# Latent attention: output products as paired column tiles, one step behind

**Profile.** How to read it: one execution, slowest core, us unless ns; L and a number is a source line. 1 busy time by engine, 2 the same in 40 slices (tenths; PEclk the granted TensorE clock), 3 DMA queues, 4 the chain that set the end, 5 groups by cost and what they waited for, 6 DMA issues and landing times. The chain is left out here.

```text
span 3706.6 us, 53269 instructions
## 1 busy us (share of the span) xinstructions
PE 3503.6 (95%) x18029; PEld 2720.1 (73%) x18029; DVE 2317.6 (63%) x3670; ACT 1879.1 (51%) x3151; POOL 443.7 (12%) x499
## 2 busy tenths in 40 slices
PE   8998889899999979998999999999998989999988
PEld 7885658588888735686888886678886767788766
DVE  3226876699988756548998885852235745303376
ACT  3115652388888610115888885331357623215574
POOL 0000002021111130001111112300001300000032
PEclk9999999899999999999999999999999999999999
DMA  6533224499999785446999997542322244323232
GB/s 243 218 142 104 72 87 166 145 392 383 375 374 376 289 309 209 144 153 240 380 379 376 376 372 281 191 174 84 118 63 88 99 146 144 127 91 103 64 109 79
DMA packets 413215, 766.13 MB, mean 207 GB/s; under 512 B 107609, under 2 KB 162545, under 8 KB 411000
## 3 DMA queue, kind: packets, MB, share of 16 engines
q1 hardware_dynamic: 390008, 711.93, 53.8%
q0 software_dynamic: 22752, 50.93, 3.7%
q10 hardware_dynamic: 288, 1.05, 0.1%
HBM read 643.00 MB, written 152.72 MB: 215 GB/s over the span
## 5 line engine op out<-in xcount | busy, mean ns | idle before, releaser
L249 DVE TENSOR_TENSOR experts_gate_lo<-weights_gate,experts_gate_hi 128x1024 fp32r<-128x1024 f32 x256 | 302.7, 1222 | 84.3 <-ACT experts_gate_hi L245 83.8
L245 ACT CAST experts_gate_hi<-weights_gate 128x1024 fp32r<-128x1024 f32 x256 | 257.5, 1056 | 130.5 <-DMA weights_gate<-in_moe_w_gate_dram 95.3
L249 DVE TENSOR_TENSOR experts_down_lo<-weights_down,experts_down_hi 128x1024 fp32r<-128x1024 f32 x256 | 296.2, 1220 | 27.9 <-ACT experts_down_hi L245 27.8
L249 DVE TENSOR_TENSOR experts_up_lo<-weights_up,experts_up_hi 128x1024 fp32r<-128x1024 f32 x256 | 296.0, 1219 | 0.3
L314 PE MATMUL project_acc<-project_wh,project_hh 128*128 128x512 f32 (+2 forms) x768 | 287.2, 374 | 0.0
L316 PE MATMUL project_acc<-project_wh,project_hl 128*128 128x512 f32 (+2 forms) x768 | 282.9, 368 | 0.0
L315 PE MATMUL project_acc<-project_wl,project_hh 128*128 128x512 f32 (+2 forms) x768 | 282.5, 368 | 0.0
L245 ACT CAST experts_up_hi<-weights_up 128x1024 fp32r<-128x1024 f32 x256 | 257.3, 1057 | 13.6 <-DMA weights_up<-in_moe_w_up_dram 10.9
L245 ACT CAST experts_down_hi<-weights_down 128x1024 fp32r<-128x1024 f32 x256 | 254.6, 1053 | 8.4 <-DMA weights_down<-in_moe_w_down_dram 8.4
L2658 ACT COPY project_row<-project_acc 128x512 f32<-128x512 f32 (+2 forms) x96 | 52.0, 542 | 365.9 <-PE project_acc L316 365.9
L314 PE MATMUL experts_gp<-experts_gate_hi,experts_xh 128*128 128x512 f32 x512 | 201.7, 394 | 12.9 <-DVE experts_xl L249 12.4
(11 more groups left out here) (532 smaller groups left out, 8285.3 us busy)
## 6 DMA issues: line engine op xcount, KB each, us to landing
weights_gate<-in_moe_w_gate_dram SPq DMA_DIRECT2D x256, 512.0 KB
weights_up<-in_moe_w_up_dram SPq DMA_DIRECT2D x256, 512.0 KB, 13.4
weights_down<-in_moe_w_down_dram SPq DMA_DIRECT2D x256, 512.0 KB, 11.0
scratch_y<-qkv_zero SPq DMA_DIRECT2D x48, 512.0 KB
pool_shared<-in_ada_w_dram SPq DMA_DIRECT2D x16, 1536.0 KB, 6.7
scratch_proj<-project_row SPq DMA_DIRECT2D x64, 256.0 KB, 2.0
head_store<-in_attn_w_qkv_dram SPq DMA_DIRECT2D x48, 256.0 KB, 3.6
scratch_qkv<-qkv_row SPq DMA_DIRECT2D x48, 256.0 KB, 2.0
```

The lines of the kernel that those rows point to most:

```text
L245: return act.copy(hi, src)
L249: return dve.tensor_tensor(lo, src, hi.bitcast(F32), ALU.subtract)
```

**Old kernel.**

| what | value |
|---|---|
| median of 3 runs | 3708.84 us (3706.74 to 3711.43) |
| the profiled execution's own time | 3708.37 us |
| its span | 3706.6 us |
| PE busy over the span | 3503.6 us (95%) |
| DVE, ACT busy over the span | 2317.6 (63%), 1879.1 us (51%) |
| first latent phase | 2640.4 to 2820.3 us |
| output products of both latent phases | 1152 PE instructions |

**Reference program.**

```python
def block(args):                       # mla(): one block of 128 query rows
    qn, qp, i0 = args
    sc = (jnp.einsum('bqhd,bkhd->bhqk', qn, k_nope)
          + jnp.einsum('bqhd,bkd->bhqk', qp, k_pe)).astype(jnp.float32) * scale
    q_chunk = (i0 + jnp.arange(Q_BLOCK)) // CHUNK
    mask = key_chunk[None, :] <= q_chunk[:, None]
    sc = jnp.where(mask, sc, -jnp.inf)
    p = jax.nn.softmax(sc, axis=-1).astype(v.dtype)
    return jnp.einsum('bhqk,bkhe->bqhe', p, v)
```

**Modification.** For the latent phases only (`diff` false):

1. The value block (64 columns) becomes the stationary side and the turned block (128 columns) moves. The result has the value columns on the partitions. Products with even key blocks go to partitions 0 to 63 of o_ps, those with odd ones to 64 to 127, so they use two column tiles (128*64) of the PE. A narrow block with one product only gets a second one with a tile of zeros.
2. All products of a step, wide and narrow, are one run (`all_outputs`), issued a step later, after the back transposes. aT is doubled for it.
3. The DVE copies the two results to SBUF (`copy_o`). A step later the PE turns them back (`outs`, 2 transposes) into a bank of tp, and the DVE adds the two halves (`sum_out`) and then scales them, two steps behind.
4. The two banks of tp are handed out in turn over five uses of a step: out, front, back, turn, narrow. A use waits for the use two before it.

```diff
+    USES = ("front", "back", "turn", "narrow") if diff else ("out", "front", "back", "turn", "narrow")
+    def bank(n, use):
+        return (len(USES) * n + USES.index(use)) % BANKS
-        aT = ph.sb("aT", [P, 12, P])
+        aT = ph.sb("aT", [P, 1 if diff else 2, 12, P])
+        if not diff:
+            oT, o_sum, nothing = ph.sb("oT", [P, 2, P]), ph.sb("o_sum", [P, 2, 2, dv]), ph.sb("nothing", [P, dv])
...
+                def taken(g):
+
+                    if g < 0:
+                        return (k_copied, 3) if g == -1 else None
+                    n, use = g // len(USES), USES[g % len(USES)]
                     what, part, ahead = turned(n)
+                    if use == "out":
+                        return (out_taken, n - 1) if n >= 2 else taken(g - BANKS)
+                    if use != "turn":
+                        return t_copied, 3 * n + ("front", "back", "narrow").index(use) + 1
...
+                    what = taken(len(USES) * n + USES.index(use) - BANKS)
...
+                    if not diff:
+                        for j in js:
+                            mm = nc.tensor.matmul(o_ps[j % 2 * dv:(j % 2 + 1) * dv, 1 - part, 0:P], vs[:, n // PAIRS % 2, j, :],
+                                                  aT[:, n % 2, at + j, :], start=(j < 2), stop=(j + 2 > last_j))
+                        if last_j == 0:
+                            mm = nc.tensor.matmul(o_ps[dv:2 * dv, 1 - part, 0:P], nothing[:, :], aT[:, n % 2, at, :], start=True, stop=True)
+                        return mm
...
+                def all_outputs(n):
+
+                    if n % PAIRS == 0:
+                        pe.wait_ge(v_in[n // PAIRS % 2], 16 * (n // PAIRS // 2) + 16)
+                    if n > 0:
+                        pe.wait_ge(o_copied, n)
+                    pe.wait_ge(t_copied, 3 * n + 3)
+                    outputs(n, 0, range(tiles_of(n)[0] + 1), B0)
+                    outputs(n, 1, range(tiles_of(n)[1] + 1), SM).then_inc(o_ready, 1)
...
+                def outs(n, at):
+
+                    pe.wait_ge(o_copied, n + 1)
+                    transposes(at, [oT[:, part, :] for part in range(2)], out_ready)
...
                     if n + 1 < N:
                         scores(n + 1, (0,))
+                    if n > 1 and not diff:
+                        bank_free(n, "out")
+                        outs(n - 2, bank(n, "out"))
                     a_wait(n, 0)
+                    bank_free(n, "front")
+                    transposes(bank(n, "front"), blocks(n, 0, range(4)), t_ready)
+                    if n > 0 and diff:
                         narrow_outputs(n - 1)
                     if n + 1 < N:
                         scores(n + 1, (1,))
+                    bank_free(n, "back")
+                    transposes(bank(n, "back"), blocks(n, 0, range(4, TILES - i)), t_ready)
...
+                    elif n > 0:
+                        all_outputs(n - 1)
...
+                if not diff:
+                    bank_free(N, "out")
+                    outs(N - 2, bank(N, "out"))
...
+                    all_outputs(N - 1)
+                    outs(N - 1, bank(N, "front"))
+                    pe.wait_ge(out_taken, N - 1)
...
+                def copy_o(n):
+                    dve.wait_ge(o_ready, n + 1)
+                    dve.tensor_copy(oT[:, :, :], o_ps[:, :, 0:P]).then_inc(o_copied, 1)
+
+                def sum_out(n, at):
+
+                    dve.wait_ge(out_ready, n + 1)
+                    if n > 1:
+                        dve.wait_ge(o_done, n - 1)
+                    dve.reduce_sum(o_sum[:, n % 2, :, :], tp[:, at, 0:2, :].rearrange("p t (h d) -> p t d h", h=2), axis=AX.X).then_inc(out_taken, 1)
...
                     if n + 1 < N:
                         maxima(n + 1, 0)
-                    if not diff and n > 0:
-                        scaled_out(n - 1)
+                    if not diff and n > 1:
+                        sum_out(n - 2, bank(n, "out"))
...
                     if n + 1 < N:
                         maxima(n + 1, 1)
+                    if not diff and n > 1:
+                        inverse_totals(n - 2)
+                        scaled_out(n - 2)
+                    if not diff and n > 0:
+                        copy_o(n - 1)
```

More of the change, by code:

```diff
@@ L728, in _, with transposes @@
             def _(pe):
-                def transposes(bank, pieces, ready):
+                def transposes(at, pieces, ready):
                     for n, piece in enumerate(pieces):
-                        last = nc.tensor.transpose(tp[0:piece.shape[-1], bank, n, :], piece, K["ident"])
+                        last = nc.tensor.transpose(tp[0:piece.shape[-1], at, n, :], piece, K["ident"])
                     last.then_inc(ready, 1)
-                def copied(n, use):
-                    if n < 0:
-                        return (k_copied, 3) if use == 3 else None
+                def taken(g):
+                    if g < 0:
+                        return (k_copied, 3) if g == -1 else None
+                    n, use = g // len(USES), USES[g % len(USES)]
@@ L745, in bank_free, with turn @@
                 def bank_free(n, use):
-                    what = copied(n, use - BANKS) if use >= BANKS else copied(n - 1, use + 4 - BANKS)
+                    what = taken(len(USES) * n + USES.index(use) - BANKS)
                     if what is not None:
                         pe.wait_ge(*what)
-                def turn(what, part, h):
+                def turn(at, what, part, h):
                     if what == "k":
                         pe.wait_ge(k_in, 16 * h + 16)
-                        transposes(FRONT if h > 1 or part else BACK, [ks[:, 4 * part + t, :] for t in range(4)], k_ready)
+                        transposes(at, [ks[:, 4 * part + t, :] for t in range(4)], k_ready)
@@ L755, in turn @@
                     else:
                         pe.wait_ge(q_in, 16 * h + 16)
-                        transposes(FRONT, [qs[:, 4 * part + t, :] for t in range(4)], q_ready)
+                        transposes(at, [qs[:, 4 * part + t, :] for t in range(4)], q_ready)
                 def scores(n, parts):
@@ L806, in _ @@
                 if not diff:
-                    pe.wait_ge(masks_ready, 2)
+                    pe.wait_ge(masks_ready, 3)
                 scores(0, (0, 1))
-                turn("k", 0, 1)
+                turn(BEFORE, "k", 0, 1)
                 for n in range(N):
@@ L829, in _ @@
+                    if diff:
+                        if i == 0:
+                            pe.wait_ge(v_in[h % 2], 16 * (h // 2) + 16)
+                        if n > 0:
+                            pe.wait_ge(o_done, n)
+                        pe.wait_ge(t_copied, 3 * n + 1)
+                        outputs(n, 0, range(4), B0)
+                    elif n > 0:
+                        all_outputs(n - 1)
                     what, part, ahead = turned(n)
                     if ahead < HEADS:
-                        bank_free(n, 2)
@@ L832, in _ @@
-                        turn(what, part, ahead)
-                    pe.wait_ge(t_copied, 3 * n + 2)
-                    outputs(n, 0, range(4, TILES - i), B0)
-                    a_wait(n, 1)
[L836 to L839, removed]
+                        bank_free(n, "turn")
+                        turn(bank(n, "turn"), what, part, ahead)
@@ new lines, in _ @@
+                    if diff:
+                        pe.wait_ge(t_copied, 3 * n + 2)
+                        outputs(n, 0, range(4, TILES - i), B0)
+                    a_wait(n, 1)
+                    bank_free(n, "narrow")
+                    transposes(bank(n, "narrow"), blocks(n, 1, range(i + 1)), t_ready)
+                if not diff:
+                    bank_free(N, "out")
+                    outs(N - 2, bank(N, "out"))
+                if diff:
+                    narrow_outputs(N - 1)
+                else:
+                    all_outputs(N - 1)
+                    outs(N - 1, bank(N, "front"))
+                    pe.wait_ge(out_taken, N - 1)
@@ L841, in _ @@
+                keep_warm(nc, K, tp[:, bank(N, USES[0]), :, :].rearrange("p a b -> p (a b)"), 3)
             @block.scalar
@@ L845, in _, with copy_k, copy_t @@
                     act.copy(maskr[:, :], mask).then_inc(masks_ready, 1)
-                def copy_k(bank, part, h):
+                def copy_k(at, part, h):
                     act.wait_ge(k_ready, 2 * h + part + 1)
                     act.copy(kT[h % 2][:, part * HALF:(part + 1) * HALF].rearrange("p (n c) -> p n c", n=4),
[L850 to L854, removed]
+                             tp[0:dq, at, :, :]).then_inc(k_copied, 1)
+                def copy_t(n, use, at, count):
+                    act.wait_ge(t_ready, 3 * n + ("front", "back", "narrow").index(use) + 1)
+                    act.copy(aT[:, 0 if diff else n % 2, at:at + count, :], tp[:, bank(n, use), 0:count, :]).then_inc(t_copied, 1)
                 def exp(n, part, mp):
@@ L881, in _ @@
```

(23 more changed lines are left out.)

29 lines of the change are left out of this document (7 added, 22 removed).

**Outcome.** About level: a run takes 0.28% more time than it did.

The changed kernel is slower: 3716.24 us median of 20 runs (3710.13 to 3720.65) against 3705.47 us (3702.06 to 3711.43), ratio 1.0028, 95% interval 1.0022 to 1.0034, 10.8 us between the medians. The forecast was -2.8 us, within 0.2%, and 3706 us with a range of 3694 to 3718. The profiled execution took 3717.67 us, its span 3715.8 us.

A forecast was written before the change was run, and what follows sets the result against it. PE was taken to bound the latent phases, busy 39.80 of 40 us. Instructions saved -29, wait for the sum +24, phase ends +2.2 gave -2.8 us: 3705.6, beside the median 3706 us, range 3694 to 3718.

The forecast's parts named there:

- -1.82 + 1.68 = -0.14 us: Latent phases, four steps: 1.82 us saved on PE instructions, 1.68 us lost to the new wait for the DVE sum.
- the wait for the sum: PE, before back transposes: waits for the DVE sum behind the wide maximum, 1.68 us for four steps, 24 us total.
- What hides: Step claiming that ACT's back copy, the results' copy, scaling and SP's later loads cause no PE wait.
- The old product: Old product instructions removed from PE, 72 a head at 0.109 us each: 7.85 us saved for four steps.
- Leaving: PE, end of each product run: leaving column-tile mode costs 0.16 us a step.
- Entering: PE, start of each product run: entering column-tile mode costs 0.10 us a step.
- The 0.05 for a restart after a wait: PE, at the back transposes: estimated 0.05 us per wait because the first weight load isn't done ahead.
- The run of tiles: PE products on two column tiles side by side: ten instructions on the fuller tile, 1.07 us, plus 0.16 to leave.
- The ends: End of each latent phase: last copy, turning back and sum are uncovered, 1.1 us a phase, 2.2 in all.
- The rule weighed: PE tile run: weight loads overlap only across row groups, so column-tile loads would stand open, 64 us; chance 5%.
- -29 and +24: Whole latent phases: 29 us saved on PE instructions against 24 us lost waiting for the DVE sum.
- the 17% for slower: Whole kernel: chance 0.17 of slower by more than 0.2%, 7.4 us; 0.31 for faster by more, 0.52 within.

The follow-up runs named there:

- e1: Changed kernel with the turn ahead of the products on PE and the query copy ahead of the result copy on DVE: 3707.35 us, ratio 1.0005.
- e5: Kernel before the change, with the turn ahead of the first four wide products instead of between the products: 3703.17 us, ratio 0.9989.
- e2: Changed kernel with back transposes between the first and second 512 columns of wide scores, DVE sum ahead of the wide maximum: 3697.24 us, ratio 0.9978.
- e9: Changed kernel with SP waiting, in the latent phases, for the first key load before issuing value and query loads: 3715.51 us, ratio 1.0027.
- e8: Changed kernel with the DVE sum done twice, the first time into a tile that nothing reads: 3736.75 us, ratio 1.0079.
- e6: Order of e1 with products in their old form, without column tiles, turning back or sum: 3704.92 us, ratio 1.0000 to the kernel before.
- e4: Changed kernel with products of even key blocks issued first, then those of odd ones, in each accumulation: 3730.66 us, ratio 1.0062.

**Why the prediction was wrong.**

It named a small gain and the change costs 10.8 us. For four steps it said -1.82 + 1.68 = -0.14 us; measured is +0.58. Step by step:

| term, us for four steps | predicted | measured |
|---|---|---|
| from the end of the wide scores to the back transposes, with the wait for the sum | 6.81 | 6.65 |
| the run with its exit | 4.92 | 4.97 |
| from the back transposes to the run, beyond 0.11 for each of them | 0.40 | 0.52 |
| the turn behind the run | 1.76 | 1.90 |
| old products removed outside the stretch of the first row (52 of the 72) | 5.67 | 5.48 |
| gap before the first scores of a head | 0.27, unchanged | 0.66 |

- *The step that failed* is "What hides". It followed the results' copy, ACT's bank and SP's list, but not the moved turn. The products were moved past the turn, so the turn now had only the narrow transposes to hide the DVE's copy of the queries. So the forecast kept a gap of 0.27 us that became 0.66: 0.39 us a head, 14 times, 5.5 us. With it the forecast would have been +2.7 us instead of -2.8. e1 took the whole 0.66 away and 9 us with it; the 0.27 that was there before is e5's.
- *The old product* was priced at 0.109 us, between two readings. The direct one, from start to next work, 0.105, was right: the longer one counts a first load that overlaps. 0.19 us for four steps outside the first row's stretch, inside the bounds given.
- *Leaving* the tiles was 0.17 against 0.16, 0.05 for the runs, and the four transposes behind a run take 0.48 instead of 0.44, 0.14 for the four steps. This second part is not in the prediction.
- *Entering* was right. Where the PE doesn't wait at the back transposes, in e2, it costs 0.09 to 0.12:

```profile
2684.79 0.60 PE L738 MATMUL mla_tp<-constants,mla_wide 128*128 128x128 f32 x4
2685.32 1.31 PE L808 MATMUL mla_o_ps<-mla_aT,mla_v 128*64 128x128 f32 x18
```

That is 0.53 us for four transposes of 0.11 and the entry. The 0.05 for a restart after a wait shows too, but behind the back transposes and not ahead of them: 0.16 less in the first row, 0.12 more in the third.
- Together: 0.39 + 0.19 + 0.05 + 0.14 - 0.16 + 0.12 = 0.73 us, against the 0.72 by which the period missed. By phases, from the cast of the identity to the last scaling, the kernel lost 3.9 us in the first (184.3 against 180.4) and 6.3 in the second (186.9 against 180.6), 10.2 in all. Twelve full periods at 0.58 are 6.9 of it and the last heads 0.8 each. The first head gained 0.4 in the first phase and lost 2.1 in the second, where the first key load is late (e9): that load is in no term of the prediction either, and its cause is open. In step 0, which has no products now, the PE also waits for ACT before the narrow transposes, where "What hides" says "no wait"; it never does in the steps with products:

```profile
3341.55 0.30 PE L738 MATMUL mla_tp<-constants,mla_narrow 128*128 128x128 f32 x1 [1.07 <-ACT mla_aT L900]
```

- *Luck:* 3716.24 lies inside 3694 to 3718 in part because the kernel before came out at 3705.47 in 20 runs and not at the 3708.84 of three. The difference missed by 13.6 us, the time itself by 10.6.
- *Right:* the wait for the sum, its place, when it ends (1.81, 1.68, 1.55 and 1.61 us behind the wide scores against 1.87, 1.73, 1.60 and 1.61) and the sum's 0.42 us. e2 and e8 show that it costs what it was said to. The run of tiles at 1.24 us, against 1.95 for the old products in one run (e6). The ends: the last scaling ends 10.60 us after the start of the last wide maximum (3506.32 to 3516.92), before 9.50: 1.1 us a phase.
- *The rule weighed* (the Trainium skill, "TensorE: Matmul & The Clock Gate", The mechanism): a load waits unless the row group differs. The 18 instructions at 1.24 us speak against it here, as the run of eight did.
- *The choice between cases:* two nearly equal terms were set against each other. A sum of -29 and +24 leaves a sign that the missed 0.39 us a head turns round by itself; the 17% for slower were too few.

**What to carry to other kernels.**

When work is moved on the bounding engine, list what stood between each pair of producer and consumer before and after, also for pairs that the change doesn't touch: a neighbour's cover may be the work that moved. When banks go round in turn, a use inherits the latest reader of the use before it; put that reader ahead of the long instruction on its engine, not behind. A gain and a loss of the same size should be settled by order first: the same tiles were 0.3% slower or 0.6% faster by the order of the lists on PE, DVE and ACT alone.

**What the runs showed of the hardware.**

Two column tiles with 64 columns each and 128 columns of fp32 moving took 1.24 us in runs of 18 and of 20, both with ten instructions on the fuller tile: 0.107 for each of these ten, and 0.17 to leave. The first transposes behind take 0.04 more, and entering costs some 0.10 us. Partners needn't be neighbours in the list: with up to six instructions of one tile in a row a run of 18 took 1.29 us against 1.24 in turn, with eight in a row 1.51, and one of 20 took 1.73 (e4). A reduction over pairs with a stride of 64 elements in PSUM took 0.41 to 0.42 us for 256 elements, like a plain one (0.42).
